# Row sums of the y norms around the MLP: eight additions on GpSimd and one product with ones, instead of eight products with ones

### Which function is being tuned?

```python
def rms_norm(x, gain):
    xf = x.astype(F32)
    y = xf * lax.rsqrt(jnp.mean(xf * xf, axis=-1, keepdims=True) + EPS)
    return (y * gain.astype(F32)).astype(x.dtype)
...
def sq_relu_mlp(h, w1, w2):
    return jnp.square(jax.nn.relu(h @ w1)) @ w2
...
        x = x + gt_m * rms_norm(jnp.concatenate([ya, yb, yc], axis=-1) @ w_out[l], g_post_mix[l])

        x = x + gt_f * rms_norm(sq_relu_mlp(modulate(rms_norm(x, g_pre_ffn[l]), sh_f, sc_f), w_ff1[l], w_ff2[l]), g_post_ffn[l])
```

### Which lines change?

For the y norms of all three chunks in the front, and of chunks 0 and 1 in the back, ScalarE writes the square of row 0 into a buffer of its own (`tot`), GpSimd adds the squares of rows 1 to 7 to it one after the other, and TensorE makes a single product with ones per chunk, behind the first product of the next chunk. Chunk 2 of the back and all x norms keep their eight products with ones. The ring of squares in the front has three buffers instead of four, the one in the back keeps four and has `tot` beside it.

```diff
--- before.py
+++ after.py
@@ -529,40 +529,81 @@
 class Norms:
 
 
-    def __init__(self, nc, e, sem, nm, cks, x, y, buf, means, updated=True):
+    def __init__(self, nc, e, sem, nm, cks, x, y, buf, means, updated=True, pooled=(), tot=None):
         self.nc, self.e, self.cks, self.x, self.y, self.means = nc, e, cks, x, y, means
         self.sq, self.mean, self.rs, self.ss = buf
+        self.ring, self.pooled, self.tot = self.sq.shape[1], pooled, tot
         self.s_sq, self.s_m, self.s_r, self.s_ys, self.s_xn, self.s_t, self.s_hi, self.s_lo = (sem(nm + n) for n in (
             "squared", "mean", "rsqrt", "y_scaled", "x_updated", "x_scaled", "hi", "lo"))
         self.s_sum = {"y": sem(nm + "y_summed"), "x": sem(nm + "x_summed")}
         self.ch = Chain(sem(nm + "newton"))
+        self.s_acc = sem(nm + "rows_added")
         self.squares, self.sums, self.updated = [], [], updated
+        self.where, self.ringed, self.added = {}, [], 0
+
+    def summed(self, kind, c, k=KT - 1):
+
+        before = sum(1 if (kind, b) in self.pooled else KT for b in range(c))
+        return before + (1 if (kind, c) in self.pooled else k + 1)
 
     def square(self, act, kind, c, k):
         a, n = self.cks[c]
-        i = len(self.squares)
-        if i >= 4:
-            was, at, row = self.squares[i - 4]
-            act.wait_ge(self.s_sum[was], KT * at + row + 1)
+        if k == 0 and (kind, c) in self.pooled:
+            if c:
+                act.wait_ge(self.s_sum[kind], self.summed(kind, c - 1))
+            dst = self.tot[kind][:, 0:n]
+        else:
+            j = len(self.ringed)
+            if j >= self.ring:
+                was, at, row = self.ringed[j - self.ring]
+                if (was, at) in self.pooled:
+                    before = sum((q, b) in self.pooled for q, b, _ in self.ringed[:j - self.ring + 1])
+                    act.wait_ge(self.s_acc, before)
+                else:
+                    act.wait_ge(self.s_sum[was], self.summed(was, at, row))
+            self.ringed.append((kind, c, k))
+            self.where[kind, c, k] = j % self.ring
+            dst = self.sq[:, j % self.ring, 0:n]
         if kind == "x" and self.updated:
             act.wait_ge(self.s_xn, KT * c + k + 1)
         src = self.x if kind == "x" else self.y
-        self.nc.scalar.activation(self.sq[:, i % 4, 0:n], src[:, k, a:a + n], ACT.Square).then_inc(self.s_sq, 1)
+        self.nc.scalar.activation(dst, src[:, k, a:a + n], ACT.Square).then_inc(self.s_sq, 1)
         self.squares.append((kind, c, k))
+
+    def gather(self, pool, kind, c, k):
+
+        n = self.cks[c][1]
+        self.sums.append((kind, c, k))
+        if k == 0:
+            return
+        pool.wait_ge(self.s_sq, self.squares.index((kind, c, k)) + 1)
+        if self.added:
+            pool.wait_ge(self.s_acc, self.added)
+        to = self.tot[kind][:, 0:n]
+        self.nc.gpsimd.tensor_tensor(to, to, self.sq[:, self.where[kind, c, k], 0:n], ALU.add).then_inc(self.s_acc, 1)
+        self.added += 1
+
+    def total(self, pe, kind, c):
+        n = self.cks[c][1]
+        if c:
+            pe.wait_ge(self.s_m, self.means.index((kind, c - 1)) + 1)
+        i = [x for x in self.squares if (x[0], x[1]) in self.pooled and x[2]].index((kind, c, KT - 1))
+        pe.wait_ge(self.s_acc, i + 1)
+        self.nc.tensor.matmul(self.ss[kind][:, 0:n], self.e.ones[:, :], self.tot[kind][:, 0:n],
+                              start=True, stop=True).then_inc(self.s_sum[kind], 1)
 
     def add(self, pe, kind, c, k):
         n = self.cks[c][1]
-        i = len(self.sums)
         if k == 0 and c:
             pe.wait_ge(self.s_m, self.means.index((kind, c - 1)) + 1)
-        pe.wait_ge(self.s_sq, i + 1)
-        self.nc.tensor.matmul(self.ss[kind][:, 0:n], self.e.ones[:, :], self.sq[:, i % 4, 0:n],
+        pe.wait_ge(self.s_sq, self.squares.index((kind, c, k)) + 1)
+        self.nc.tensor.matmul(self.ss[kind][:, 0:n], self.e.ones[:, :], self.sq[:, self.where[kind, c, k], 0:n],
                               start=(k == 0), stop=(k == KT - 1)).then_inc(self.s_sum[kind], 1)
         self.sums.append((kind, c, k))
 
     def average(self, dve, kind, c):
         n = self.cks[c][1]
-        dve.wait_ge(self.s_sum[kind], KT * (c + 1))
+        dve.wait_ge(self.s_sum[kind], self.summed(kind, c))
         self.nc.vector.tensor_scalar(self.mean[kind][:, 0:n], self.ss[kind][:, 0:n], 1.0 / D, EPS, ALU.mult, ALU.add)\
             .then_inc(self.s_m, 1)
 
@@ -670,18 +711,22 @@
         flat = sb("aa", [P, 2 * MG * TOK])
         aa = flat[:, :].bitcast(F16).rearrange("p (g h j t) -> p g h j t", g=2, h=2, j=MG)
         wout = flat[:, 0:KT * KT * P].bitcast(F16).rearrange("p (n h w) -> p n h w", n=KT, h=2)
-        front_sq = flat[:, KT * KT * P:KT * KT * P + 2048].rearrange("p (i n) -> p i n", i=4)
-        back_sq = flat[:, 0:2048].rearrange("p (i n) -> p i n", i=4)
+        front = flat[:, KT * KT * P:KT * KT * P + 2048].rearrange("p (i n) -> p i n", i=4)
+        front_sq, front_tot = front[:, 0:3, :], {"y": front[:, 3, :]}
+        back = flat[:, 0:2560].rearrange("p (i n) -> p i n", i=5)
+        back_sq, back_tot = back[:, 0:4, :], {"y": back[:, 4, :]}
         r = sb("r", [P, TOK])
         mean = {"y": r[:, 0:512], "x": r[:, 512:1024]}
         rs = {"y": sb("rs_y", [P, 2, 512]), "x": sb("rs_x", [P, 2, 512])}
         acc = st.enter_context(nc.psum_tensor(nm + "acc", [P, 2, 3 * 512], F32))
         ss = {k: st.enter_context(nc.psum_tensor(nm + "ss_" + k, [P, 512], F32)) for k in ("y", "x")}
         bank = lambda i: acc[:, i % 6 // 3, i % 3 * 512:(i % 3 + 1) * 512]
-        F = Norms(nc, e, sem, nm + "front_", cks, x, y, (front_sq, mean, rs, ss), [(k, c) for c in range(NC) for k in ("y", "x")])
+        F = Norms(nc, e, sem, nm + "front_", cks, x, y, (front_sq, mean, rs, ss), [(k, c) for c in range(NC) for k in ("y", "x")],
+                  pooled=[("y", c) for c in range(NC)], tot=front_tot)
         B = Norms(nc, e, sem, nm + "back_", cks, x, y, (back_sq, mean, rs, ss),
                   [("y", 0), ("x", 0), ("y", 1), ("y", 2), ("x", 1), ("x", 2)] if first
-                  else [("y", c) for c in range(NC)])
+                  else [("y", c) for c in range(NC)],
+                  pooled=[("y", 0), ("y", 1)], tot=back_tot)
         s_load = [sem(f"{nm}w_loaded{i}") for i in range(3)]
         s_x = [sem(f"{nm}x_loaded{c}") for c in range(NC)]
         (s_whi, s_wlo, s_o, s_yo, s_up0, s_relu0, s_sq0, s_ahi0, s_alo0, s_out, s_relu, s_sqd, s_ahi, s_alo, s_added,
@@ -890,6 +935,13 @@
                                 bank(i).rearrange("p (b n) -> p b n", b=w // 2), ACT.Copy).then_inc(s_te, 1)
                             i += 1
 
+            @block.gpsimd
+            def _(pool):
+                for s in range(NC * KT):
+                    F.gather(pool, "y", s // KT, s % KT)
+                for s in range(2 * KT):
+                    B.gather(pool, "y", s // KT, s % KT)
+
             @block.tensor
             def _(pe):
                 for s in range(NC * KT):
@@ -900,8 +952,8 @@
                     if s >= 6:
                         pe.wait_ge(s_yo, s - 5)
                     product(m, bank(s), e.hh, KT, 0, P, a, n).then_inc(s_o, 1)
-                    if s:
-                        F.add(pe, "y", (s - 1) // KT, (s - 1) % KT)
+                    if s and s % KT == 0:
+                        F.total(pe, "y", s // KT - 1)
                     for k in range(KT):
                         if x_due(first, 0, k) == s:
                             F.add(pe, "x", 0, k)
@@ -920,7 +972,7 @@
                         pe.wait_ge(s_relu0, u - 5)
                     product(U0 + j, bank(s), e.hh, KT, 0, P, a, n).then_inc(s_up0, 1)
                     if u == 0:
-                        F.add(pe, "y", NC - 1, KT - 1)
+                        F.total(pe, "y", NC - 1)
                     for k in range(KT):
                         if x_due(first, 2, k) == s:
                             F.add(pe, "x", 2, k)
@@ -954,8 +1006,10 @@
                     else:
                         pe.wait_ge(s_added7, s - 5)
                     product(D7 + o // 2, bank(s), aa[:, (NG - 1) % 2], MG, o % 2 * P, 2 * P, a, n).then_inc(s_d7, 1)
-                    if s:
-                        B.add(pe, "y", (s - 1) // KT, (s - 1) % KT)
+                    if s in (KT, 2 * KT):
+                        B.total(pe, "y", s // KT - 1)
+                    if s > 2 * KT:
+                        B.add(pe, "y", 2, s - 2 * KT - 1)
                     for k in range(KT):
                         if first and back_due(k) == s:
                             B.add(pe, "x", 0, k)
@@ -1103,7 +1157,7 @@
                     B.average(dve, "y", 2)
                     B.newton(dve, "y", 2)
                     B.update(dve, l, 40, 2, 0, 8)
-        assert F.squares == F.sums and B.squares == B.sums
+        assert sorted(F.squares) == sorted(F.sums) and sorted(B.squares) == sorted(B.sums)
 
 
```

### Where does the old version spend its time?

The page is one execution under the profiler, slowest core; times in us unless marked ns, Lnnn a source line. Parts: engine busy times, 40 slices in busy tenths (PEclk is TensorE's granted clock), DMA queues, the critical chain, the costliest instruction groups (busy, mean ns, idle before and its releaser), DMA issues. The chain is left out here.

```text
span 3785.5 us, 45714 instructions
## 1 busy us (share of the span) xinstructions
PE 3409.6 (90%) x18969; PEld 1682.2 (44%) x18969; DVE 1982.5 (52%) x2923; ACT 1211.7 (32%) x1786; POOL 636.5 (17%) x372
## 2 busy tenths in 40 slices
PE   4999568999899999999997898677999899999997
PEld 2655432222246555555553554522322464444444
DVE  5682978466535333333337682976565363333334
ACT  3222643344444211111114222642344342221112
POOL 0000310678700000000000000301789100000000
PEclk8999888899999999999998999887999999999999
DMA  5210034100130111111101210051000301111111
GB/s 209 68 37 2 4 142 159 42 1 11 28 112 1 51 43 41 40 40 40 45 23 56 68 35 4 4 211 36 1 9 12 117 18 51 50 51 56 51 45 45
DMA packets 216735, 194.71 MB, mean 51 GB/s; under 512 B 10647, under 2 KB 180818, under 8 KB 216530
## 3 DMA queue, kind: packets, MB, share of 16 engines
q1 hardware_dynamic: 216530, 191.81, 16.1%
HBM read 168.00 MB, written 14.68 MB: 48 GB/s over the span
## 5 line engine op out<-in xcount | busy, mean ns | idle before, releaser
L705 PE MATMUL feed_acc<-feed_aa,feed_w 128*128 128x512 f16 (+1 forms) x3936 | 763.5, 355 | 0.0
L705 PE MATMUL feed_acc<-hh,feed_w 128*128 128x512 f16 (+1 forms) x3936 | 753.6, 354 | 5.2 <-DVE feed_w L987 5.2
L705 PEld LDWEIGHTS feed_acc<-feed_aa,feed_w 128*128 128x128 f16 x3936 | 388.7, 99 | 377.5 <-issue 15.3
L705 PEld LDWEIGHTS feed_acc<-hh,feed_w 128*128 128x128 f16 x3936 | 386.0, 98 | 369.9 <-DVE feed_w L987 5.8
L341 PE MATMUL in_acc<-hh,in_w 128*128 128x512 f16 (+1 forms) x2088 | 399.2, 354 | 75.3 <-DVE in_w L331 62.9
L1910 POOL TENSOR_TENSOR at_accp<-at_accp,at_p 128x1024 f32<-128x1024 f32 x192 | 451.4, 2351 | 90.2 <-ACT at_p L1943 82.3
L1964 DVE TENSOR_REDUCE at_mx<-at_small 128x1 f32<-128x512 f32 (+1 forms) x492 | 316.9, 686 | 251.4 <-PE at_small L2020 248.9
L1943 ACT ACTIVATE at_p<-at_sT 128x1024 f32<-128x1024 f32 x246 | 251.9, 1024 | 355.3 <-PE at_sT L2050 355.3
L341 PEld LDWEIGHTS in_acc<-hh,in_w 128*128 128x128 f16 (+1 forms) x2088 | 207.9, 100 | 264.4 <-DVE in_w L331 63.4
L1046 DVE SCALAR_TENSOR_TENSOR y<-feed_acc,y 128x1280 f32<-128x1280 f32 (+1 forms) x96 | 130.3, 1357 | 331.5 <-PE feed_acc L705 331.5
L1033 DVE TENSOR_TENSOR feed_r<-feed_r 128x1280 f32<-128x1280 f32 (+1 forms) x56 | 76.1, 1359 | 418.7 <-ACT feed_r L840 418.7
(11 more groups left out here) (295 smaller groups left out, 3944.2 us busy)
## 6 DMA issues: line engine op xcount, KB each, us to landing
pre<-in_w_ff SPq DMA_DIRECT2D x84, 512.0 KB, 4.0
pre_wada<-in_w_ada SPq DMA_DIRECT2D x20, 2048.0 KB, 7.9
feed_stage<-in_w_ff SPq DMA_DIRECT2D x44, 512.0 KB, 3.7
in_stage<-in_w_in SPq DMA_DIRECT2D x36, 512.0 KB, 4.2
set_wada<-in_w_ada SPq DMA_DIRECT2D x4, 2048.0 KB, 15.8
pre<-in_w_out SPq DMA_DIRECT2D x12, 512.0 KB, 4.9
x<-x_scratch SPq DMA_DIRECT2D x3, 2048.0 KB, 9.9
xin<-in_x SPq DMA_DIRECT2D x8, 512.0 KB, 7.1
```

What stands on the lines that cost most here:

```text
L705: last = nc.tensor.matmul(out[:, b:b + cn], w[:, wh, k, m0:m0 + P], src[:, sh, k, a + b:a + b + cn], start=(k == 0 and wh == 0 and sh == 0 ...
```

### How long did it take before?

| | before |
|---|---|
| time of a run, median of 3 | 3785.56 us |
| span of the profiled execution | 3785.5 us |
| PE busy | 3409.6 us (90%) |
| DVE busy | 1982.5 us (52%) |
| ACT busy | 1211.7 us (32%) |
| POOL (GpSimd) busy | 636.5 us (17%) |
| front of `feed`, layer 1 and layer 2: first y sum to last x sum | 1048.0 to 1202 us, 2965.9 to 3087 us |
| back of `feed`, layer 1 and layer 2: first y sum to the end of the stage | 1964.5 to 2090 us, 3697.7 to 3785.5 us |

### What did the forecast say?

TensorE was taken to bound the front of both layers, VectorE the end of the back. Of 48.4 us of TensorE time removed, the front should give 26 and the back 18, 44 us in all: 3741 us, between 3731 and 3755.

### Faster or slower?

The kernel now needs 0.99% less time.

The kernel takes 3749.29 us (median of four runs, 3747.47 to 3752.02) against 3785.82 us before in the same series: 36.5 us less, a ratio of 0.9901 with a 95% interval of 0.9888 to 0.9914. It is faster, by 1.0%. The forecast of 3741 us was 8 us too low and its range of 3731 to 3755 us holds the time.

The account below looks back on a forecast made before the run.

Parts of the forecast that it names:

- The sum of the TensorE time: Fronts and backs of both layers: removing seven products with ones per pooled chunk frees 48.4 us of TensorE.
- The front's share arrives nearly whole, 26 of 27 us: Front of both layers: 26 of the 27 us taken out become gain, since VectorE waits there for the sums.
- The back gives 18 of its 21 us: Back of both layers: 18 of the 21 us taken out become gain, less surely than in the front.
- GpSimd's additions cost a delay of the sums, about 5 us: Back: GpSimd's addition delays the four sums by 1 to 2 us each, about 5 us; in the front it is hidden.
- the additions' contention with VectorE: GpSimd's 70 additions slow VectorE's updates and evacuations beside them; named only as a risk, with no size of its own.
- the sentence on how the time might end on the other side: Slowed VectorE and waits at x sums eat all the gain and 10 us more: 3796 us; slower by over 0.2%: 0.03.
- TensorE can run ahead in chunk 1 of the back: Back, chunk 1: TensorE, which stood 5.04 us for a square, runs ahead through six banks, giving some us more.
- The x sums at places fitted to the slower pace: The x sums, placed in the program for the slower pace, might make TensorE wait; part of the risk of 3796 us.
- The end of layer 1 is VectorE's: Back of layer 1: VectorE sets the end, being busy 24.79 of the last 25 us.

### Why was the prediction right, and by what it missed?

The main cause of the gain is TensorE time: 70 products with ones were taken out of stages in which TensorE sets the pace. Each held it for 0.86 us at 512 tokens and 0.44 us at 256, 48.4 us in sum. With GpSimd's additions left out, so that nothing but this remained, the kernel took 3737.95 us, 48.2 us less than before (interval 42 to 55 us). GpSimd's additions take 11.3 us of it back, and 36.5 us are left (3749.29 us against 3785.82 us); the forecast had 44 us.

Point by point:

- **The sum of the TensorE time was right**: 48.4 us worked out, 48.2 us by the run without additions, 47.2 us by its four stages. That it fits to 0.2 us is chance: the front of layer 2 and the back of layer 1 gained 2.7 us less than was taken out of them, the back of layer 2 1.7 us more.
- **"The front's share arrives nearly whole, 26 of 27 us" was a little high.** The pooled front alone made the kernel 24.2 us faster; by the traces its stages gave 14.6 of 15.1 us in layer 1 and 8.6 of 12.2 us in layer 2. In layer 2 VectorE's chain came too late: TensorE stood 1.84 us for the squares of a chunk's x sum, a wait that is neither in the kernel before nor in the one without additions. With the additions on a buffer of their own, which nothing waits for, 1.52 us of it are there, so it is mostly VectorE held up. That stage took 121.69 us, and 119.13 us without the additions.
- **"The back gives 18 of its 21 us" was too high**: 7.3 and 6.5 us by the traces.
- **"GpSimd's additions cost a delay of the sums, about 5 us" was right in its size, and not in its places.** Taking GpSimd's results out of the sums' way, with the additions still running, gave 4.3 us; since those additions were also shorter (median 1.02 us instead of 1.27 us), the delay is at most that. The forecast had 1 to 2 us at each of the back's four sums; it lies mostly in the back of layer 2 (82.88 us against 80.14 us), and the back of layer 1 shows none of it (126.44 us against 126.65 us).
- **The step that failed is that the additions' contention with VectorE stood in the sum with nothing**, and only in the sentence on how the time might end on the other side. It is the larger half of their cost: 70 additions on a buffer of their own, which no engine waits for, cost 6.3 us (3744.23 us against 3737.95 us) though they are shorter than the real ones (median 1.02 us instead of 1.27 us), and fills in their place, which read nothing, none (3737.45 us). In the changed kernel VectorE's 48 x updates of 512 tokens take 42.4 us instead of 35.0 us, and its work in all 18.2 us more. What TensorE doesn't wait for is free: in the front of layer 1 the additions on a buffer of their own cost 0.0 us. What it waits for can cost more than the delay: in the back of layer 1 the longer wait (4.06 us against 3.35 us) is followed by products at the lower granted clock, 4.54 us for three instead of 2.84 us. The forecast had no term for the clock either.
- **"TensorE can run ahead in chunk 1 of the back" was half right.** It did, eight products in 10.64 us, and then stood 10.16 us at the one sum of the chunk, because the last square still stands behind VectorE's updates in VectorE's program (7.14 us of the wait remain without any addition; beside additions that nothing waits for it is 8.79 us, since the updates themselves are held up). A wait of an engine that is ahead isn't removed by taking out the instruction at which it waits; it goes to the next one. What this gave is small: without additions that stage gained 10.8 us for 9.1 us of TensorE time. With them it is more than eaten up.
- **The x sums at places fitted to the slower pace cost little by themselves, and more together with the additions.** In the back of layer 1 TensorE now waits 4.30 us for the squares of chunk 0's first x sums, which it doesn't before. It waits 3.35 us for them without the additions too, and there the stage gained 10.3 us for 12.0 us taken out, so 1.7 us are lost. With the additions the stage gained 7.3 us: when the first three x sums of chunk 0 are done it is 3.0 us later in the stage than without them, 1.4 us since they start later and 1.6 us since they run mostly at the lower clock. Moving the places was not tried.

The end of layer 1 is VectorE's, as forecast: from the first evacuation of chunk 2 to the next stage it takes 73.32 us before, 72.99 us after and 73.01 us without additions.

The form of the contention can be read in the trace of the changed kernel: an addition issued beside VectorE's updates takes 2.18 us for 1.26 us, and the x update that stands behind it takes 1.76 us for 0.74 us, up to the addition's end. Fills of the spare buffer, which read nothing, left the x updates at 749 ns (744 before) and the kernel at 3737.45 us. The Trainium skill, on its page "SBUF — State Buffer", section "Who interferes with whom", says that a VectorE instruction with two SBUF inputs contends with a GpSimd instruction that reads SBUF, and not with one that only writes it. Both halves agree with these runs. The same page of the Trainium skill, section "SBUF: two separate sides", adds that the one that starts first has the shared ports for its whole instruction and the other blocks. The 1.02 us that the x update waits out, of the addition's 1.26 us, agree; but the same addition was issued at 1983.70 us and also waited for a VectorE instruction that started only at 1984.07 us, so the time of issue alone doesn't say who is first.

The two halves of the change, run alone, gave 24.2 us (front) and 8.6 us (back), 32.8 us and not 36.5; the back's stages gained 4.1 us less than in the whole change. By the traces 2.7 us of that are TensorE at the lower granted clock behind waits of the same length, and 1.4 us lie behind the last matmul. What stays open is what sets the length of such a spell of the lower clock.

### What carries over to other kernels?

When small products stand between the large ones of an engine that sets the pace, their sum is what taking them out can give, and it can be read from the starts of neighbouring rows. When the work moves to GpSimd, price two things: the delay of the last result, and every VectorE instruction with two SBUF inputs that runs beside it, even where GpSimd has time to spare and nobody waits for it. Count of the second only what the engine that sets the pace will wait for, and look at its granted clock behind a wait that grows: here 0.7 us more of waiting came with 1.7 us of slower products. Where an engine waits for another one's fixed order of work, taking out the instruction that waits moves the wait to the next one; look for what the released time would meet.

### What did the runs show of the hardware?

One addition of 128x512 took up to 6.4 us, five times its usual 1.27 us, in the front of layer 1. GpSimd's instructions on that line, after the change (durations in ns: min/median/max), and its timeline there:

```profile
L583 POOL TENSOR_TENSOR feed_aa<-feed_aa x70: 723/1266/6435, 1052.1 to 3705.7; 128x512 f32<-128x512 f32 x42, 128x256 f32<-128x256 f32 x28
```

```profile
1119.92 9.26 POOL L583 TENSOR_TENSOR feed_aa<-feed_aa 128x512 f32<-128x512 f32 x3 [9.30 <-ACT feed_aa L570]
1132.36 1.26 POOL L583 TENSOR_TENSOR feed_aa<-feed_aa 128x512 f32<-128x512 f32 x1 [3.18 <-ACT feed_aa L570]
```

The timeline of VectorE at that moment:

```profile
1119.84 0.75 DVE L645 SCALAR_TENSOR_TENSOR y<-x,mod,feed_rs_x 128x512 f32<-128x512 f32 x1
...
1123.15 2.08 DVE L659 SCALAR_TENSOR_TENSOR hh<-y,mod,hh 128x512 f16<-128x512 f32 x3
```

The addition was issued at 1119.92, and VectorE went on with eight two-input instructions one after the other, at 0.75 us each and not held up by it, until 1125.2. Only then did the addition run: 5.3 us of waiting and 1.2 us of work. It cost nothing here, since the sum of the chunk is taken at 1133.77 us, behind the additions that follow.

The same two lines of VectorE's program, again without a gap between them, didn't keep GpSimd out in the front of layer 2. The timelines of GpSimd and VectorE there:

```profile
3012.55 0.97 POOL L583 TENSOR_TENSOR feed_aa<-feed_aa 128x256 f32<-128x256 f32 x1 [7.67 <-ACT feed_aa L570]
...
3012.19 0.75 DVE L645 SCALAR_TENSOR_TENSOR y<-x,mod,feed_rs_x 128x512 f32<-128x512 f32 x1
3012.85 1.22 DVE L659 SCALAR_TENSOR_TENSOR hh<-y,mod,hh 128x512 f16<-128x512 f32 x1
```

This addition got in behind one instruction of VectorE's (0.97 us instead of 0.73 us), and the next one waited for it (1.22 us instead of 0.75 us). So neither side always loses, and the runs don't show what decides it. A latency taken from one undisturbed addition can be five times too short.
